# Pair order in a projection stage: three plain pairs in a row, a gate pair behind the shared-key pair, later rotation slots, and query copies ahead of the low keys

## The chip, the core and the metric

The kernel runs on one core of one Trainium2 chip. The metric is the device time of one execution in microseconds. TensorE (PE), VectorE (DVE), ScalarE (ACT), GpSimd (POOL) and SyncE (SP, which only issues transfers here) each run their own program in order and wait for each other on semaphores.

## What is computed

One decoder layer on 4096 tokens of width 1024. The input is normalised, multiplied with one combined projection, and the columns go to three head groups; each group's output is gated, and one output projection, a norm and the residual follow.

```python
u = rms_norm(h, pre_norm[l])
proj = jnp.einsum('bsd,de->bse', u, w_in[l])
qa, ka, va, ga, qb, kb, vb, gb, qc, gc = jnp.split(proj, IN_SPLITS, axis=-1)
qa = apply_partial_rope(...); ka = apply_partial_rope(...)   # group A: banded, window 128, sinks
qb = apply_partial_rope(...); kb = apply_partial_rope(...)   # group B: three dilations
...                                                          # group C: 256 memory tokens
y = jnp.concatenate([oa * silu(ga), ob * silu(gb), oc * silu(gc)], axis=-1)
h = h + rms_norm(jnp.einsum('bse,ed->bsd', y, w_out[l]), post_norm[l])
```

Queries and keys are kept as a high and a low part (`qk_hi`, `qk_lo`), since products are made from three passes of a reduced format: high by high, high by low, low by high.

## The kernel before, in words

The change lies in `project_stage` (lines 57 to 975), the first of the stages. It makes the projection in four quarters of 1024 tokens. Each quarter runs over twelve pairs of 128-column tiles, in the order of `PAIRS` (line 43). A pair is a 2 by 2 block product (two column tiles by two chunks of 512 tokens) made with seven products in place of eight (`NJ = 7`), each of 12 matmuls (lines 837 to 841). Pair g, product j is called slot j of pair g; every engine's program is written as a `slot(g, j)` run over all pairs and products, and work on a pair's results is placed in later slots: slot 7 of a pair is slot 0 of the next.

The kinds of pair: "G" gates (SiLU on ScalarE, one store for each of four blocks), "V" values (turned by TensorE, nine stores for each block), "R" query and key tiles with rotation in all four blocks, "L" the shared-key tile and one plain tile (rotation in blocks "11" and "12", which have 64 rows to rotate and two stores for each part), "P" plain parts, "C" queries of group C. R, L, P and C give a high part (ScalarE, `out`, line 456) and a low part (VectorE, `low`, line 604).

What sets the order:
- `ACT_AT` and `DVE_AT` (lines 149, 150) give the slot in which each block's high and low part is made, in the order "11", "22", "12", "21"; `CROSS_AT` (line 152) the slot of a rotated block's first product with the tables. `rope` (line 642) writes the rotation's instructions out by slot: `shuffle`, `straight`, `across`, `both` (lines 614 to 640).
- Results pass through rings: `out_a` with four buffers for high parts, `out_b` with two for low parts, rotated blocks and copied values. `claim_b` (line 198) waits until the buffer's last store has landed.
- SyncE issues in one queue, slot by slot (line 365): the next pair's weight loads (`next_w`), then the stores due from the slot before (`store_a` at 320 to 336, the value stores at 326 to 333, `store_b` at 342).
- `join` (lines 719, 724) adds partial results on VectorE: step 0 in slot 3, which products 4 and 5 wait for, step 1 in slot 5, which product 6 waits for. `low_w` (557) splits a weight two products ahead.
- x is turned by TensorE in slot 3 of pairs 2 to 9 in the first three quarters (line 811), followed by `keep` (594) in slot 4. `add_u` and `high_u` / `low_u` build the next quarter's operands in the last two pairs. `first_operands` (lines 477, 700) does so for the first quarter within its first pair.
- In the fourth quarter `differ` (line 738, slots `DIFFER_AT`) makes differences of the output weights, which GpSimd stores (946). In the first quarter GpSimd makes the sums of the weights (928 to 939).
- At its end GpSimd waits for the key stores, loads the first queries (959) and keys (967) of group B, the constants (969 to 973), and copies the queries into two more orders (`spread_queries`). All engines then meet at the stage's barrier.

## Time and profile before

| | us |
|---|---|
| median of three runs | 2210.32 (2208.32 to 2212.29) |
| the profiled execution, device time | 2209.57 |
| its span, first to last instruction | 2207.5 |
| PE busy | 2067.1 (94%) |
| DVE busy | 1547.2 (70%) |
| ACT busy | 1352.9 (61%) |
| POOL busy | 112.9 (5%) |

The profile is one execution. Times in it count from the span's first instruction. A row of a window gives its length and then the busy time (and count of instructions) of PE, PEld, DVE, ACT and POOL. PEclk is the granted clock of TensorE as a share of 2.4 GHz. The pairs of the first quarter begin at 33.7 us, those of the second at 314.5, of the third at 561.7 and of the fourth at 808.9; the last product ends at 1071.0. What follows, the three attention groups and the output projection, is not edited.

### The profile page before, as it was taken

How to read it: one execution, taken by the hardware profiler on the slowest of the kernel's cores; microseconds unless marked ns; L12 is line 12 of the kernel's file. 1: busy time of each engine (PE TensorE's matmuls, PEld its weight loads, DVE VectorE, ACT ScalarE, POOL GpSimd, SP SyncE). 2: the span in 40 equal slices, each digit the busy share in tenths (PEclk: the TensorE clock that was granted, in tenths of full speed). 3: DMA queues.
4: the chain of work that ended last, by engine and by line, in shares of the span. 5: the costliest groups of instructions: out<-in, count | busy, mean ns of one | idle time of the engine just before them, and what ended most of it. 6: DMA issues, size and time to landing. Idle time of an engine off the chain costs nothing. (4 is left out here: it accounts for less than half of the span.)

```text
span 2207.5 us, 39338 instructions
## 1 busy us (share of the span) xinstructions
PE 2067.1 (94%) x12892; PEld 1727.5 (78%) x12892; DVE 1547.2 (70%) x4410; ACT 1352.9 (61%) x3520; POOL 112.9 (5%) x116
## 2 busy tenths in 40 slices
PE   5989899999999999998889999999999999899998
PEld 4778678878888788886778887887777878688886
DVE  6464574545664574335489999799699988888887
ACT  6454364544654464333599989899689988533333
POOL 1232310000000000000200000000000000000000
PEclk7999999999999999999889999899899999899999
DMA  4466656766576747577886796696869996355443
GB/s 154 154 210 218 218 197 191 235 195 223 151 232 206 241 150 247 205 230 262 190 159 118 133 173 130 117 177 122 156 140 215 224 237 181 106 172 171 158 163 116
DMA packets 431608, 401.40 MB, mean 182 GB/s; under 512 B 203920, under 2 KB 328976, under 8 KB 426560
## 3 DMA queue, kind: packets, MB, share of 16 engines
q1 hardware_dynamic: 422992, 364.80, 61.9%
q0 software_dynamic: 8432, 34.30, 5.1%
q8 instruction: 97, 1.59, 0.3%
q14 instruction: 87, 0.71, 0.1%
HBM read 255.62 MB, written 143.39 MB: 181 GB/s over the span
## 5 line engine op out<-in xcount | busy, mean ns | idle before, releaser
L839 PE MATMUL p_ps<-p_u_hi,p_w_hi 128*128 128x512 f32 x1344 | 537.6, 400 | 31.3 <-DVE p_ps L719 14.8
L841 PE MATMUL p_ps<-p_u_hi,p_w_lo 128*128 128x512 f32 x1344 | 529.0, 394 | 0.0
L840 PE MATMUL p_ps<-p_u_lo,p_w_hi 128*128 128x512 f32 x1344 | 528.6, 393 | 0.0
L1616 ACT ACTIVATE probs<-probs,a_stat 128x256 f32<-128x256 f32 (+1 forms) x896 | 434.4, 491 | 56.8 <-DVE a_stat L1450 53.8
L557 DVE TENSOR_TENSOR p_w_lo<-p_w_raw,p_w_hi 128x512 fp32r<-128x512 f32 x336 | 240.4, 717 | 325.5 <-ACT p_w_hi L413 323.9
L413 ACT ACTIVATE p_w_hi<-p_w_raw 128x512 fp32r<-128x512 f32 x336 | 210.9, 628 | 332.8 <-PE p_ps L841 320.3
L839 PEld LDWEIGHTS p_ps<-p_u_hi,p_w_hi 128*128 128x128 f32 x1344 | 256.3, 191 | 90.5 <-issue 23.0
L841 PEld LDWEIGHTS p_ps<-p_u_hi,p_w_lo 128*128 128x128 f32 x1344 | 255.5, 190 | 55.0
L1450 DVE CUSTOM_DVE_ANT_0 probs<-a_ps_s,fixed 128x256 f32<-128x256 f32 (+1 forms) x704 | 251.6, 396 | 65.3 <-PE a_ps_s L1349 62.7
L840 PEld LDWEIGHTS p_ps<-p_u_lo,p_w_hi 128*128 128x128 f32 x1344 | 256.5, 191 | 51.2
L1403 PE MATMUL a_ps_o<-a_pT,a_v 128*64 128x128 f32 x3320 | 259.5, 287 | 28.6 <-ACT a_pT L1640 26.8
L1419 PE MATMUL a_ps_t<-fixed,probs 128*128 128x128 f32 x1660 | 261.5, 279 | 6.3 <-ACT a_pT L1640 4.5
L1539 DVE TENSOR_SCALAR probs<-probs,a_coef 128x256 f32<-128x256 f32 (+1 forms) x896 | 263.6, 339 | 3.0
L1403 PEld LDWEIGHTS a_ps_o<-a_pT,a_v 128*64 128x64 f32 x3320 | 183.4, 139 | 86.4 <-ACT a_pT L1640 50.5
L1640 ACT ACTIVATE a_pT<-a_ps_t 128x512 f32<-128x512 f32 (+1 forms) x412 | 230.1, 562 | 20.7 <-PE a_ps_t L1419 20.6
L1348 PE MATMUL a_ps_s<-k_hi,q 128*128 128x256 f32 (+1 forms) x672 | 217.0, 341 | 15.2 <-PEq L267 10.1
L1419 PEld LDWEIGHTS a_ps_t<-fixed,probs 128*128 128x128 f32 x1660 | 197.0, 144 | 14.1 <-DVE probs L1539 7.2
L1349 PE MATMUL a_ps_s<-k_lo,q 128*128 128x256 f32 (+1 forms) x672 | 191.6, 302 | 0.0
L1616 ACT ACTIVATION_READ_ACCUMULATOR probs<-probs,a_stat 128x1 f32 x896 | 176.9, 197 | 0.0
L1348 PEld LDWEIGHTS a_ps_s<-k_hi,q 128*128 128x128 f32 x672 | 137.0, 204 | 44.7 <-issue 33.2
L2223 PE MATMUL f_ps<-f_w_lo,parts_hi 128*128 128x512 f32 x384 | 150.0, 391 | 0.0
L2222 PE MATMUL f_ps<-f_w_hi,parts_hi 128*128 128x512 f32 x368 | 144.5, 393 | 5.7 <-DVE probs L2138 4.1
(202 smaller groups left out, 2757.2 us busy)
## 6 DMA issues: line engine op xcount, KB each, us to landing
p_w_raw<-in_w_in SPq DMA_DIRECT2D x156, 256.0 KB, 3.2
p_w_raw<-scratch_w_s SPq DMA_DIRECT2D x144, 256.0 KB, 3.5
scratch_qk_hi<-p_out_a SPq DMA_DIRECT2D x80, 256.0 KB, 4.0
scratch_qk_lo<-p_out_b SPq DMA_DIRECT2D x80, 256.0 KB, 3.8
a_v<-scratch_v SPq DMA_DIRECT2D x40, 512.0 KB, 7.5
scratch_gate<-p_out_a SPq DMA_DIRECT2D x64, 256.0 KB, 3.8
scratch_v<-p_out_a SPq DMA_DIRECT2D x256, 64.0 KB, 2.3
a_gate<-scratch_gate SPq DMA_DIRECT2D x64, 256.0 KB, 6.5
```

The lines of the kernel that those rows point to most:

```text
L413: nc.scalar.activation(w_hi[:, m % 3, :, :], w_raw[:, entry(j, g), :, :], ACT.Copy).then_inc(w_hi_ready, 1)
L557: nc.vector.tensor_tensor(w_lo[:, m % 3, :, :], w_raw[:, entry(j, g), :, :], w_hi[:, m % 3, :, :].bitcast(F32), ALU.subtract).then_inc(w_l ...
L839: nc.tensor.matmul(bank, hi, u_hi[j][:, k, :], start=j < 2 and k == 0, stop=False, skip_group_check=True)
L840: nc.tensor.matmul(bank, hi, u_lo[j][:, k, :], start=False, stop=False, skip_group_check=True)
L841: last = nc.tensor.matmul(bank, lo, u_hi[j][:, k, :], start=False, stop=k == KH - 1, skip_group_check=True)
L1348: nc.tensor.matmul(out, w, keys_of(keys_hi, u), start=True, stop=False)
L1403: last = nc.tensor.matmul(place_of(ps_o[j * HD:(j + 1) * HD, bank % 2, :], u), v[name][:, half, tile, :], pT[:, e % 4, j, at * P:(at + 1) ...
L1419: last = nc.tensor.transpose(ps_t[:, e % 2, j, at * P:(at + 1) * P], probs[:, s, 2 * e + j, at * P:(at + 1) * P], ident[:])
L1450: last = nc.vector.tensor_tensor_reduce(out=probs[:, s, 2 * slot + j, a:], in0=ps_s[:, slot % NS, j, a:], in1=masks[u.kind][:, a:], scale= ...
L1539: last = nc.vector.tensor_scalar(place, place, coef[:, s, u.column:u.column + 1], None, ALU.mult)
L1616: last = nc.scalar.activation(place, place, ACT.Exp, scale=-1.0, bias=stat[:, s, 0, u.column:u.column + 1], accum_out=stat[:, s, 1, u.colu ...
L1640: nc.scalar.activation(pT[:, e % 4, :, a[0]:], ps_t[:, e % 2, :, a[0]:], ACT.Copy).then_inc(turned_copied, 1)
```

## The change

`PAIRS` puts the third plain pair behind the second (V1 and L each move back by one), exchanges the places of G2 and C, so that L is followed by G2 and C by G3. R's blocks "12" and "21" move one slot later; L's "12" moves three slots later (shuffle 10, products 11, sum 12, high part 13, low part 14) and the low part of its "21" from slot 9 to 10, which exchanges the two blocks' places in the ring. `DIFFER_AT` moves three to five slots earlier. The first quarter's conversions 4 to 6 are spread over slots 2 to 4. GpSimd's waits for keys count R, P and L alone, the query copies stand ahead of the low keys, and SyncE waits at its end for the last low stores.

```diff
-PAIRS = (("G", 0), ("V", 0), ("R", 0), ("G", 1), ("P", 0), ("P", 1), ("V", 1), ("L", 0), ("P", 2), ("C", 0), ("G", 2), ("G", 3))
+PAIRS = (("G", 0), ("V", 0), ("R", 0), ("G", 1), ("P", 0), ("P", 1), ("P", 2), ("V", 1), ("L", 0), ("G", 2), ("C", 0), ("G", 3))
...
-        DIFFER_AT = ((8, 6), (9, 1), (9, 4), (9, 6))
+        DIFFER_AT = ((8, 1), (8, 3), (9, 1), (9, 3))
...
-        ACT_AT = {..., "L": (7, 5, 10, 7), "R": (7, 9, 12, 14), "V": (6, 7, 8, 9)}
-        DVE_AT = {..., "L": (7, 6, 11, 9), "R": (8, 10, 13, 15)}
+        ACT_AT = {..., "L": (7, 5, 13, 7), "R": (7, 9, 13, 15), "V": (6, 7, 8, 9)}
+        DVE_AT = {..., "L": (7, 6, 14, 10), "R": (8, 10, 14, 16)}
-        CROSS_AT = {"R": {"11": 4, "22": 7, "12": 10, "21": 12}, "L": {"11": 4, "12": 8}}
+        CROSS_AT = {"R": {"11": 4, "22": 7, "12": 11, "21": 13}, "L": {"11": 4, "12": 11}}
...
-                    if quarter < 3 and i == 9 and j == 5:
+                    if quarter < 3 and i == 10 and j == 2:
                         sp.wait_ge(rope_step, 24 * (quarter + 1))
                         load_tables(quarter + 1)
...
                 sp.wait_ge(m_stored, 48)
+                for b in range(2):
+                    sp.wait_ge(b_stored[b], stored_before(B_AT, len(B_AT) + (b - len(B_AT)) % 2, 2))
...
-                    for k in {0: (1,), 1: (2, 4), 2: (5,), 3: (6,)}.get(j, ()):
+                    for k in {0: (1,), 1: (2,), 2: (4,), 3: (5,), 4: (6,)}.get(j, ()):
                         high_u(0, k)
...
                     if j == 2:
                         low_u(0, 4)
+                    if j == 3:
                         low_u(0, 5)
-                    if j == 3:
                         add_u(0, "T4")
+                    if j == 4:
                         low_u(0, 6)
...
-                keys_end = max(n for (g, _), n in A_NO.items() if kind_of(g) in DVE_AT) + 1
+                keys_end = max(n for (g, _), n in A_NO.items() if kind_of(g) in "RPL") + 1
...
-                lows_end = max(n for (g, _), n in B_NO.items() if kind_of(g) in DVE_AT) + 1
+                lows_end = max(n for (g, _), n in B_NO.items() if kind_of(g) in "RPL") + 1
...
                     if n:
+                        pool.wait_ge(early.q_loaded, 32)
+                        spread_queries(nc, early.q, early.q_copied)
                         pool.wait_ge(multiplied, NJ * (G - 1) + 1)
...
-                pool.wait_ge(early.q_loaded, 32)
-                spread_queries(nc, early.q, early.q_copied)
```

The lines of `rope` move with the tables above (R: 10 to 13 become 11 to 14; L: 7 to 9 become 10 to 12).

## Rows read from the trace of the kernel before

**Rows 1.** Windows, projection stage: stretch, length, busy us by engine, PEclk, DMA share, GB/s
```profile
33.70:1071.00 1037.30, 989.97 (x4434) 813.71 (x4432) 564.76 (x779) 489.76 (x790) 103.22 (x101) 0.98 0.65 206
```
**Rows 2.** Windows, one pair each: P0; P2 by quarter; C, G2, G1, P1
```profile
395.30:415.23 19.93, 19.93 (x93) 16.59 (x92) 9.50 (x16) 11.68 (x19) 0.53 (x1) 1.00 0.72 226
...
222.25:255.17 32.92, 22.64 (x93) 17.95 (x92) 17.80 (x26) 12.05 (x22) 12.14 (x9) 0.84 0.62 182
476.99:503.22 26.23, 23.02 (x93) 18.80 (x92) 13.51 (x24) 10.57 (x19) 0.53 (x1) 0.87 0.72 222
724.18:750.38 26.20, 21.80 (x93) 17.92 (x92) 13.36 (x24) 10.57 (x19) 0.53 (x1) 0.93 0.72 222
981.69:1010.92 29.23, 22.13 (x85) 17.74 (x84) 12.66 (x22) 8.52 (x15) 0.00 (x0) 0.82 0.66 200
1010.92:1031.73 20.81, 19.32 (x85) 15.69 (x84) 14.93 (x17) 7.38 (x13) 1.82 (x3) 1.00 0.80 293
1031.73:1051.76 20.03, 19.32 (x85) 15.69 (x84) 8.79 (x12) 7.48 (x13) 5.08 (x7) 1.00 0.97 310
...
111.99:140.22 28.23, 22.16 (x94) 17.35 (x92) 22.75 (x32) 13.82 (x23) 13.06 (x9) 0.94 0.57 188
...
922.60:941.64 19.04, 19.04 (x86) 15.77 (x84) 9.24 (x14) 8.46 (x15) 4.18 (x8) 1.00 0.91 345
```
**Rows 3.** Timeline of SyncE, second quarter: start, us, what it issues
```profile
454.43 0.43 SPq L326 DMA_DIRECT2D scratch_v<-p_out_a  x1
...
484.89 1.24 SPq L342 DMA_DIRECT2D scratch_qk_lo<-p_out_b  x2
```
**Rows 4.** Timeline of VectorE, L's "12" by quarter: start, us, [idle before, releaser]
```profile
240.86 0.69 DVE L628 COPY p_out_b<-p_ps 64x512 f32<-64x512 f32 x1 [8.89 <-DMA scratch_qk_lo<-p_out_b]
...
487.94 0.69 DVE L628 COPY p_out_b<-p_ps 64x512 f32<-64x512 f32 x1 [6.18 <-DMA scratch_qk_lo<-p_out_b]
...
995.29 0.69 DVE L628 COPY p_out_b<-p_ps 64x512 f32<-64x512 f32 x1 [8.84 <-DMA scratch_qk_lo<-p_out_b]
```
**Rows 5.** Timeline of VectorE, fourth quarter: the first difference of the output weights
```profile
1010.34 2.29 DVE L738 TENSOR_TENSOR p_spare<-p_raw 128x2048 f32<-128x2048 f32 x1
```
**Rows 6.** Timeline of VectorE, first quarter, in G1
```profile
127.00 0.69 DVE L629 TENSOR_TENSOR p_out_b<-p_ps,p_cos 128x512 f32<-128x512 f32 x1 [1.81 <-DMA scratch_qk_lo<-p_out_b]
...
129.92 1.77 DVE L557 TENSOR_TENSOR p_w_lo<-p_w_raw,p_w_hi 128x512 fp32r<-128x512 f32 x1
...
134.11 1.21 DVE L594 TENSOR_TENSOR p_raw<-p_ps_t,p_gain 128x1024 f32<-128x1024 f32 x1
135.23 0.69 DVE L724 TENSOR_TENSOR p_c<-p_ps,p_p 128x512 f32<-128x512 f32 x1
```
**Rows 7.** Timeline of ScalarE, VectorE and TensorE, first pair
```profile
47.68 1.92 ACT L424 ACTIVATE p_u_hi<-p_raw 128x2048 fp32r<-128x2048 f32 x1 [5.27 <-DVE p_raw L577]
...
49.98 0.62 ACT L413 ACTIVATE p_w_hi<-p_w_raw 128x512 fp32r<-128x512 f32 x1
...
50.63 0.69 DVE L557 TENSOR_TENSOR p_w_lo<-p_w_raw,p_w_hi 128x512 fp32r<-128x512 f32 x1 [2.98 <-ACT p_w_hi L413]
...
66.62 0.47 PE L839 MATMUL p_ps<-p_u_hi,p_w_hi 128*128 128x512 f32 x1 [2.57 <-DVE p_c L724]
```
**Rows 8.** Timeline of GpSimd, end of the stage
```profile
1045.95 0.53 POOL L959 DMA_DIRECT2D q<-scratch_qk_hi  x1 [11.46 <-DMA scratch_qk_lo<-p_out_b]
...
1061.44 2.43 POOL L983 CAST q<-q 128x512 fp32r<-128x512 f32 x4
```
**Rows 9.** The barrier's line: ns min/median/max, first and last start; who waited (us, times)
```profile
L267 POOLq DRAIN  x1: 20507/20507/20507, 1060.1 to 1060.1; - x1
...
  PE a_ps_s L1348: 10.1, 1
```
**Rows 10.** DMA queues from 1046 to 1078 us: packets, MB, share of 16 engines
```profile
q0 software_dynamic: 1600, 5.98, 78.0%
q1 hardware_dynamic: 1202, 2.18, 19.7%
```

More of the change, by code:

```diff
@@ L147, in u_number @@
             return NJ * quarter + (FIRST.index(j) if quarter == 0 else j)
-        ACT_AT = {"G": (4, 5, 6, 7), "C": (4, 5, 6, 7), "P": (4, 5, 6, 7), "L": (7, 5, 10, 7), "R": (7, 9, 12, 14), "V": (6, 7, 8, 9)}
-        DVE_AT = {"C": (5, 6, 7, 8), "P": (5, 6, 7, 8), "L": (7, 6, 11, 9), "R": (8, 10, 13, 15)}
+        ACT_AT = {"G": (4, 5, 6, 7), "C": (4, 5, 6, 7), "P": (4, 5, 6, 7), "L": (7, 5, 13, 7), "R": (7, 9, 13, 15), "V": (6, 7, 8, 9)}
+        DVE_AT = {"C": (5, 6, 7, 8), "P": (5, 6, 7, 8), "L": (7, 6, 14, 10), "R": (8, 10, 14, 16)}
         ROPE = {"R": BLOCKS, "L": ("11", "12")}
-        CROSS_AT = {"R": {"11": 4, "22": 7, "12": 10, "21": 12}, "L": {"11": 4, "12": 8}}
+        CROSS_AT = {"R": {"11": 4, "22": 7, "12": 11, "21": 13}, "L": {"11": 4, "12": 11}}
         COPY_AT = {"11": 4, "12": 6, "21": 7}
@@ L658, in rope @@
                             shuffle(g, "12")
-                        if at == 10:
+                        if at == 11:
                             straight(g, "12")
                             across(g, "12")
-                        if at == 11:
+                        if at == 12:
                             both(g, "12")
                             shuffle(g, "21")
-                        if at == 12:
+                        if at == 13:
                             straight(g, "21")
                             across(g, "21")
-                        if at == 13:
+                        if at == 14:
                             both(g, "21")
@@ L677, in rope @@
                             both(g, "11")
-                        if at == 7:
+                        if at == 10:
                             shuffle(g, "12")
-                        if at == 8:
+                        if at == 11:
                             straight(g, "12")
                             across(g, "12")
-                        if at == 9:
+                        if at == 12:
                             both(g, "12")
```

## The prediction, as it was put on record

> **What bounds the kernel now.** I read the windows by stage first. The projection stage runs from 33.7 to 1071.0 us and TensorE is busy for 990 of its 1037 us [rows 1]; the attention stages behind it are untouched by the change, so only the projection and the hand-over to the first attention stage can move. Inside the projection I cut the span at the first product of each pair. A pair without a transpose of x takes 19.04 us (7 products of 2.72 us), a plain pair with that transpose 19.93 [rows 2]. These are the floor: TensorE never idles in them. What stands above it is one place per quarter, the pair behind the shared-key pair, P2: 32.92, 26.23, 26.20 and 29.23 us in the four quarters, and besides it G1 in the first quarter with 28.23 [rows 2].
>
> Why P2 is long is read from the SyncE queue and VectorE together. SyncE issues the value pair's 36 stores and everything behind them back to back: the first at 454.43, and only at 484.89 does the low store of the shared-key block "11" go out, two issues in 1.24 us, 0.62 each [rows 3]. Nine stores per value block are over 5 us of issue against a product of 2.72 us, so the queue falls behind by design. VectorE meanwhile sits at the block "12": out_b has two buffers, "12" takes the one that "11" held, and its first instruction waits 6.18 us until that store has landed, 8.89 us in the first quarter and 8.84 in the fourth [rows 4]. Behind it in VectorE's order stand the weights' low parts and the join that product 4 of P2 needs. So the wait is a queue's lateness handed on through a two-deep ring, not work.
>
> **The change part by part.** *L's late blocks and the pair behind.* V1 still stands directly ahead of L, so SyncE's order and lateness up to that store stay as they are; I take the landing times from rows 4 unchanged. What changes is what needs the landed buffer: now the low part of "21" in slot 10 (product 3 of the following pair) and not "12" in slot 8 (product 1). The pair behind is a gate pair with no VectorE outputs of its own, and in slot 3 the join for product 4 and one weight split stand ahead of the waiting instruction, so TensorE is held only at product 6, by the join of slot 5. Between the landing and the end of that join VectorE has five instructions of about 0.69 (a low part, a weight split, and the copy and two products of the rotation) [rows 4], the gain product, 1.21, and the join itself, 0.69 [rows 6]: 3.4 + 1.2 + 0.7 = 5.3 us.
> - Second quarter: the buffer is free 487.94 - 476.99 = 10.95 us into the following pair [rows 2, 4]; 10.95 + 5.3 = 16.3. Product 6 of a 19.93 us pair starts at 19.93 - 2.72 = 17.2. The margin is 0.9 us, so nothing is held and 26.23 becomes 19.93: -6.3. The third is the same, 26.20 to 19.93: -6.3.
> - First quarter: 240.86 - 222.25 = 18.6 into the pair; + 5.3 + 2.72 = 26.6 in place of 32.92: -6.3.
> - Fourth quarter: 995.29 - 981.69 = 13.6. There is no gain product, but the fourth of the output-weight differences stands in the same slot 3, 2.29 us [rows 5]: 5.3 - 1.21 + 2.29 = 6.4, + 13.6 + 2.72 = 22.7 in place of 29.23: -6.5. The differences leave the two pairs behind, which stand at 20.81 and 20.03 against 19.04 [rows 2]: -2.8. Sum -9.3. Against it, the four 1 MB stores of the differences now go out while SyncE is behind with the value stores; how far this delays the landing no row shows. Bounds: nothing, or the 8.84 - 6.18 = 2.7 us by which the fourth quarter's wait already exceeds the second's [rows 4]. Nearest is the middle, 1.3: -8.
>
> *R's late blocks one slot later.* In the three later quarters the pair behind R has no stall to remove. In the first, VectorE waits 1.81 us for the same kind of store, and then meets GpSimd's weight sums: three instructions of the 1.77 kind (one is shown) where others take 0.69, all ahead of the join at 135.23 that TensorE waits for [rows 6]. One slot later the wait falls behind the landing, and what is queued between it and the join shrinks to work that is done before the sums begin: 1.81 + 3 x 1.08 = 5.0 us off G1's 28.23. Bounds: 1.8 (the wait alone) and 8.3 (all of 28.23 - 19.93); I take -5.
>
> *First conversions spread.* ScalarE converts operand 4 (from 47.68) ahead of the copy of product 1 and of a weight, which comes at 49.98; VectorE had idled 2.98 us for that weight [rows 7]. After the change that weight comes before, VectorE goes on at 47.65 with the weight, then waits for operand 4 until 47.68 + 1.92 = 49.6, 1.3 us: 2.98 - 1.3 = 1.7 us earlier, and this carries to the last product at 66.62, which waits for VectorE [rows 7]. The first join also comes ahead of one operand subtraction. Bounds 0 and 3; I take -2.
>
> *Moves that cost nothing by these rows.* C goes into a place without the transpose and G2 into one with it: 0.89 changes place. C's four low parts (2.8 us of VectorE) now lie beside the next quarter's two 2.3 us subtractions in a pair of 19 us; VectorE is busy 13 to 18 us in the pairs that stall and less elsewhere, so TensorE covers it; without that cover it is 2.8 us a quarter. The rotation tables are loaded three SyncE slots later, behind a rotation that ended four slots before; behind them in the queue are only weights due a whole pair later. SyncE's new wait at its end has nothing behind it but the stage's barrier.
>
> *The hand-over.* The last product of the stage ends at 1071.0 [rows 1] and TensorE then idles 10.1 us at the stage's barrier. GpSimd's drain, from 1060.1 for 20.5 us, ends at 1080.6 [rows 9]: the barrier waits for GpSimd's own transfers, which began at 1045.95, as soon as the last low store had landed [rows 8], 25 us ahead of the stage's end. From there to 1078 the 16 DMA engines are full: GpSimd's queue takes 78.0% of 32 us, 25 us, and SyncE's 19.7%, 6.3 us for 2.18 MB [rows 10]. After the change the condition ends with L, whose last low part is written in the first slot of C: 38 us (two pairs of 19.04) less some 3.4 to that instruction and some 3.5 to the landing, so 31 us ahead of the end. But C's eight stores, three weights and four gate stores, 3.75 MB or 3.75 x 6.3 / 2.18 = 10.8 us, now share the engines: 25 + 10.8 - 31 = 4.8 us behind the end, in place of 1078 - 1071 = 7. That is -2.2, with bounds 0 and 8 (the drain no longer last); I take -2. The query copies ahead of the low keys add a wait for the query loads, with the low keys and the constants queued behind it on GpSimd; four high-key loads are already in the transfer queue by then, and cover it. Without that cover it costs the copies' time, 2.43 us for four of the five [rows 8]. The five copies now run beside C's low parts; a VectorE instruction that meets GpSimd took 1.77 in place of 0.69 [rows 6], so at most 5 x 1.1 us of VectorE time, off TensorE's path. The Trainium skill, SBUF — State Buffer, "SBUF: two separate sides", calls this port an exclusive lock where the loser is blocked for the whole instruction; the trace agrees, the 1.77 is a 0.69 behind a piece of GpSimd work, and the rule speaks against moving copies forward beside VectorE work.
>
> **The sum.** First quarter -2 - 5 - 6.3, second -6.3, third -6.3, fourth -8, hand-over -2: -35.9 us. From the profiled execution, 2209.57 (its span of 2207.5 and 2.1 around it): 2173.7. The three runs have their median 0.75 higher, so 2174.
>
> **The rivals.**
> - *The wait moves with the block.* "21" waits for the same store, and the margin of 0.9 us is thin. It decides from 0.9 us on: if the store lands 3 us later, the middle quarters are held 2.1 each and the outer ones 3 each, 10 in all; with 5 us 18 in all: 2185 to 2192, middle 2189. For it: the issues stand back to back with no spare time [rows 3]. Against it: nothing is added to SyncE ahead of that store.
> - *Everything comes clear.* The fourth quarter comes down to 19.04 in all three pairs (-13) and the barrier no longer waits for GpSimd (-8): -47, 2163.
> - *The hand-over gains nothing*, since the earlier loads only share full engines: +2, 2176. The full 32 us of rows 10 speak for it. The Trainium skill, DMA: Bandwidth & Descriptors, "Issuing engines are not separate DMA queues", says so as a rule: transfers of all issuers run on the same 16 engines and interleave.
> - *The change does not do what it says*: another ring wait ends last at the same length and the time stays at 2208 to 2212.
> - *Slower.* R's "21" is multiplied one slot later, and ScalarE's copy in slot 1 of the pair after next overwrites its bank: two products of lead, 5.4 us. From a VectorE delay of 5.4 us on, TensorE waits. With a delay like the 8.89 of rows 4, 3.5 us in each quarter, 14, and with L's waits only moved: 2224. Against it: R's pairs are at their floor in three quarters.
>
> **Chances.** Forecast 0.52, hand-over without gain 0.10, wait moves 0.17, all clear 0.12, no effect 0.04, slower 0.05. Range 2158 to 2191: it takes in the forecast with its bounds, the clear case and most of the moved wait. A measurement tells about 0.2% (4.4 us) from no change: faster 0.91, same 0.04, slower 0.05.
>
> **What would show it.** Right: the pair behind L near 20 us in the middle quarters and 23 to 27 in the outer ones, the block "12" there without a wait, a short wait before L's "21" low part, G1 of the first quarter near 23, GpSimd's first query load about 31 us ahead of the stage's end. Wrong: a pair behind L over 23 us in the middle quarters, a new stall in C or R, or a drain that ends as late as now.

## The result, and the profile of the changed kernel

The changed kernel takes 2192.57 us (median of five runs) beside 2212.09 us for the kernel before, measured with it: a ratio of 0.992, with a 95% interval of 0.9894 to 0.9945. It is faster, by about half of what was forecast: 2174 us was predicted, with a range that ended at 2191. One run of the experiment with the differences in V1 took 6885 us, three times as long as its fellows, and the time given for that experiment is the median of the other three.

In the two profiled executions the span goes from 2207.5 to 2191.9 us, 15.6 us. Cut as in the prediction, at the first product of each pair, that is:

| stretch | before, us | after, us | forecast | measured |
|---|---|---|---|---|
| first quarter | 280.8 | 284.1 | -13.3 | +3.3 |
| second quarter | 247.2 | 241.2 | -6.3 | -6.0 |
| third quarter | 247.2 | 241.6 | -6.3 | -5.6 |
| fourth quarter | 262.1 | 260.7 | -8 | -1.4 |
| TensorE's gap at the hand-over | 10.1 | 4.4 | -2 | -5.7 |
| behind it | 1126.5 | 1126.3 | 0 | -0.2 |

The middle quarters and the hand-over did what was expected of them or more. The first and the fourth quarter did not. The windows of the changed kernel, with the columns of [rows 1, 2], in this order: in the first quarter G1, P1, the gate pair G2 behind L, and G3; G2 in the second and third quarter; G2, C and G3 in the fourth.

```profile
111.00:132.14 21.14, 20.56 (x93) 16.44 (x92) 18.23 (x28) 13.23 (x22) 11.43 (x9) 1.00 0.60 205
152.07:178.03 25.96, 22.90 (x93) 18.72 (x92) 11.99 (x17) 9.53 (x17) 6.77 (x6) 0.87 0.63 209
239.78:270.13 30.35, 23.26 (x93) 18.18 (x92) 18.64 (x23) 12.62 (x21) 12.73 (x8) 0.90 0.56 161
289.58:317.77 28.19, 21.48 (x86) 17.26 (x85) 17.30 (x16) 14.23 (x17) 2.49 (x3) 0.88 0.63 207
500.21:520.34 20.13, 20.13 (x94) 16.52 (x92) 12.14 (x21) 11.06 (x18) 0.00 (x0) 1.00 0.74 218
741.41:761.98 20.57, 20.22 (x94) 16.52 (x92) 11.84 (x21) 11.06 (x18) 0.00 (x0) 1.00 0.69 215
992.37:1021.50 29.13, 21.73 (x86) 17.45 (x84) 14.88 (x20) 8.52 (x15) 1.27 (x2) 0.83 0.81 272
1021.50:1040.72 19.22, 19.22 (x85) 15.91 (x84) 8.53 (x12) 7.48 (x13) 8.29 (x11) 0.99 0.84 212
1040.72:1061.30 20.58, 19.50 (x85) 15.50 (x83) 6.98 (x10) 6.33 (x11) 7.18 (x11) 1.00 1.03 299
```

Beside [rows 2] the reader is to see four things. G1 of the first quarter is cleared, 28.23 to 21.14, more than was asked. But P1, two pairs behind it, is now at 25.96 where it was 20.3, and G3 at 28.19 where it was 19.5: two stalls that the kernel before did not have. The pair behind L is clear in the middle quarters, and hardly shorter than before in the first (32.92 to 30.35) and the fourth (29.23 to 29.13). And PEclk, the granted clock, is below 0.95 in just the pairs that stall.

**Where the first quarter's stalls come from.** SyncE, GpSimd, VectorE and ScalarE around P1 (starts at 152.07), then SyncE, GpSimd and VectorE around G3 (starts at 289.58); start, us, and in brackets the idle time before and what ended it:

```profile
144.43 0.32 SPq L336 DMA_DIRECT2D scratch_qk_hi<-p_out_a  x1
153.29 0.33 SPq L278 DMA_DIRECT2D p_w_raw<-in_w_in  x1
...
151.47 1.75 POOL L942 TENSOR_TENSOR p_w_raw<-p_w_raw 128x512 f32<-128x512 f32 x1
...
164.18 0.69 DVE L606 TENSOR_TENSOR p_out_b<-p_ps,p_out_a 128x512 f32<-128x512 f32 x1 [5.30 <-DMA scratch_qk_lo<-p_out_b]
...
164.97 1.15 ACT L439 ACTIVATE p_spare<-p_spare,p_ss 128x1024 f32<-128x1024 f32 x1 [5.46 <-DVE p_ss L589]
...
277.32 0.46 SPq L298 DMA_DIRECT2D p_cos<-in_cos  x1
...
278.41 0.36 SPq L278 DMA_DIRECT2D p_w_raw<-in_w_in  x1
...
284.83 1.56 POOL L931 TENSOR_TENSOR p_w_raw<-p_w_raw 128x512 f32<-128x512 f32 x1 [16.73 <-DMA p_w_raw<-in_w_in]
...
291.57 0.33 SPq L278 DMA_DIRECT2D p_w_raw<-in_w_in  x1
...
303.09 0.69 DVE L606 TENSOR_TENSOR p_out_b<-p_ps,p_out_a 128x512 f32<-128x512 f32 x1 [5.98 <-DMA scratch_qk_lo<-p_out_b]
```

In the first quarter alone GpSimd makes four sums of weights for each pair, in the weights' own buffers. A weight load that overwrites one waits in SyncE's queue until the fourth sum is done, and the sums in turn wait for weights that SyncE loads. So SyncE stands still from 144.75 to 153.29, until the last sum ends at 153.22, with P0's low stores queued behind it; VectorE then waits for a buffer of out_b (5.30 us at 164.18). Behind that in its order stands a small step of the norm of x, for which ScalarE waits (164.97), and TensorE stands 3.1 us for ScalarE's x before it can turn it. The same happens up to 291.57 with C's low stores, and costs G3; there TensorE waits 6.7 us for VectorE's join itself.

**Where the fourth quarter's stall comes from.** SyncE's first value store of V1, two groups of four such stores, and L's block "11"; then VectorE at L's "21", the last difference, and the join that TensorE waits for. The last three lines are SyncE in the kernel before: the first value store of V1, the second group of four, and L's block "11":

```profile
970.65 0.43 SPq L326 DMA_DIRECT2D scratch_v<-p_out_a  x1
...
973.17 2.45 SPq L333 DMA_DIRECT2D scratch_v<-p_out_a  x4
...
986.18 3.59 SPq L333 DMA_DIRECT2D scratch_v<-p_out_a  x4
...
1006.90 1.23 SPq L342 DMA_DIRECT2D scratch_qk_lo<-p_out_b  x2
...
1009.98 0.69 DVE L606 TENSOR_TENSOR p_out_b<-p_ps,p_out_a 128x512 f32<-128x512 f32 x1 [7.19 <-DMA scratch_qk_lo<-p_out_b]
1010.59 2.28 DVE L741 TENSOR_TENSOR p_raw<-p_raw,p_spare 128x2048 f32<-128x2048 f32 x1
...
1015.42 0.68 DVE L727 TENSOR_TENSOR p_c<-p_ps,p_p 128x512 f32<-128x512 f32 x1
```
```profile
959.97 0.43 SPq L326 DMA_DIRECT2D scratch_v<-p_out_a  x1
...
968.17 4.30 SPq L333 DMA_DIRECT2D scratch_v<-p_out_a  x4
...
991.89 1.24 SPq L342 DMA_DIRECT2D scratch_qk_lo<-p_out_b  x2
```

From the first value store to the end of the "11" store SyncE needs 37.5 us (970.65 to 1008.13). It needed 33.2 before (959.97 to 993.13). Two things are longer in it. Five value stores take 1.0 to 1.5 us each where the others take 0.4 to 0.6, two of them in the second group shown; they come within 5 us of GpSimd's issues of the 1 MB stores of the differences (979.60, 985.60). That these lengthen them is not shown: the kernel before has one value store of 2.45 us, in the group at 968.17, with no such store near. And SyncE waits for VectorE's low parts of weights, which stand behind the differences of 2.3 us each.

**What a stall costs behind it.** Two windows of the fourth quarter's G2, the stall at product 6 and the product itself:

```profile
1006.00:1016.20 10.20, 2.85 (x13) 2.03 (x11) 6.17 (x8) 0.70 (x2) 0.72 (x1) 0.78 0.87 300
1016.20:1021.50 5.30, 5.26 (x13) 4.13 (x13) 1.79 (x3) 2.19 (x4) 0.00 (x0) 0.50 0.87 273
```

TensorE idles 7.40 us, and the product behind that runs at a granted clock of 0.50, the 1.2 GHz level: 5.26 us in place of 2.72. In the first quarter the products behind the three stalls take 4.77 (P1), 5.25 (G2) and 4.95 us (G3). So each such stall costs 2.0 to 2.5 us more than its own length, and the prediction's sums had 2.72 for this product everywhere. The Trainium skill, TensorE: Matmul & The Clock Gate, section "HAM oscillation — how this bites in real kernels", describes this: TensorE waits for transfers, falls to the half clock, and the next work starts at it. The trace agrees as to the clock, with the 5.26 us, though what TensorE waits for here is VectorE.

### The profile page after: what moved, and what is told of

It is laid out like the page before. It is cut to its first block and busy times, and to the rows that moved or that the text cites. A ratio compares the mean times of both kernels' runs of the same rounds, so it can differ in the third digit from the quotient of the medians.

```text
span 2191.9 us, 39339 instructions
## 1 busy us (share of the span) xinstructions
PE 2066.0 (94%) x12892; PEld 1727.6 (79%) x12892; DVE 1554.9 (71%) x4410; ACT 1352.7 (62%) x3520; POOL 114.3 (5%) x116
## 5 line engine op out<-in xcount | busy, mean ns | idle before, releaser
L842 PE MATMUL p_ps<-p_u_hi,p_w_hi 128*128 128x512 f32 x1344 | 537.6, 400 | 37.1 <-DVE p_c L727 19.7
L1641 ACT ACTIVATE a_pT<-a_ps_t 128x512 f32<-128x512 f32 (+1 forms) x412 | 228.8, 559 | 20.7 <-PE a_ps_t L1420 20.5
L1349 PEld LDWEIGHTS a_ps_s<-k_hi,q 128*128 128x128 f32 x672 | 136.3, 203 | 37.4 <-issue 27.8
```

Source lines behind the costliest of these rows:

```text
L842: nc.tensor.matmul(bank, hi, u_hi[j][:, k, :], start=j < 2 and k == 0, stop=False, skip_group_check=True)
L1349: nc.tensor.matmul(out, w, keys_of(keys_hi, u), start=True, stop=False)
```

## The experiments

Each is the changed kernel with one edit, or with several where that is said, beside runs of the kernel before on the same chip; times are medians, and the interval is that of the ratio. The kernel before took 2212 us beside the changed kernel and 2205 to 2206 on the chips of the experiments, so these are compared by their ratios and by the pairs in their profiles. Each profile is one execution.

### First quarter: R's blocks in their old slots

```diff
-        ACT_AT = {"G": (4, 5, 6, 7), "C": (4, 5, 6, 7), "P": (4, 5, 6, 7), "L": (7, 5, 13, 7), "R": (7, 9, 13, 15), "V": (6, 7, 8, 9)}
+        ACT_AT = {"G": (4, 5, 6, 7), "C": (4, 5, 6, 7), "P": (4, 5, 6, 7), "L": (7, 5, 13, 7), "R": (7, 9, 12, 14), "V": (6, 7, 8, 9)}
-        CROSS_AT = {"R": {"11": 4, "22": 7, "12": 11, "21": 13}, "L": {"11": 4, "12": 11}}
+        CROSS_AT = {"R": {"11": 4, "22": 7, "12": 10, "21": 12}, "L": {"11": 4, "12": 11}}
...
```

VectorE's low parts of R and its rope steps go one slot back with them.

> The changed kernel with R's blocks back in their old slots, nothing else undone. Theory: in the first quarter SyncE's queue and GpSimd's weight sums, which wait for each other, run late after the first value pair, and TensorE pays for that lateness once, wherever the next VectorE ring wait ends it. Then G1 of the first quarter is 28 us again (it was 28.2 before, 21.1 in the changed kernel), P1 falls from 26.0 back to about 20.3, and the quarter keeps its length of 284 us within 3; the other quarters stay within 0.5 us. Rival: the wait that R's later slots remove is a gain of its own, and P1's long pair comes from elsewhere (the order of pairs, the first pair's conversions). Then G1 is longer by 7 us and P1 stays at 26, so the quarter is 291 us.

Measured: 2196.86 us, ratio 0.9957 (0.9942 to 0.9971). G1 and P1 of the first quarter:

```profile
111.37:139.49 28.12, 22.41 (x93) 17.51 (x92) 22.75 (x32) 13.80 (x23) 12.87 (x9) 0.94 0.55 189
159.45:179.72 20.27, 20.16 (x93) 16.52 (x92) 10.18 (x16) 9.53 (x17) 6.10 (x5) 1.00 0.68 231
```

With G1's stall back, P1's is gone. The 28.12 of G1 give SyncE and GpSimd the time to catch up, and what is saved there is in part paid two pairs later. How much varies: in five kernels with the same first quarter (the changed one and those that edit only what comes after it) P1 takes 21.7 to 26.0 us and the quarter 277.5 to 284.1, against 285.4 here. So of the 7 us that R's move takes from G1, 1.5 to 5.7 come back at P1, 3.3 in the mean. The changed kernel's own profile is the dearest of the five: 2.0 of its 5.7 are the product behind P1's stall at the half clock (4.77 us), which takes 2.84 where P1 is at 21.7. The result lies between theory and rival: the move has a gain of its own, 3.8 us in the mean of the five, beside the 5 forecast, and the totals (0.9957 here, 0.992 for the changed kernel) lean the same way. The fourth quarter is not within the 0.5 us expected: it is 1.3 longer, and the gap behind it 1.8 shorter.

### First quarter: a slot's stores ahead of its weight load

```diff
+                    first = g < NP and all(kind_of(of) != "V" for of, _ in highs)
+                    if first:
+                        for of, which in highs:
+                            store_a(of, which)
+                        for of, which in lows:
+                            store_b(of, which)
                     if g < G:
                         if j == 0:
                             next_w(6, g + 1)
...
+                    if not first:
+                        for of, which in highs:
...
```

Here highs and lows are the blocks that are due in the slot.

> The changed kernel, where SyncE in the first quarter issues the stores that are due in a slot ahead of the slot's weight load, except value stores. Theory: the low stores stand behind a weight load that waits for GpSimd's sums, and that wait, not the issuing itself, is what VectorE's ring waits end on in P1 (5.7 us over a plain pair) and G3 (8.7 us). Then both fall to about 20 us, G2 (30.4) falls by a few us, and the first quarter of 284 us loses 10 to 16 us: about 2180. Rival: SyncE's time for issuing is full after each value pair whatever the order in a slot; then the long pairs move by one place but the quarter stays within 4 us of 284.

Measured: 2181.06 us, ratio 0.988 (0.9857 to 0.9903); the first quarter takes 273.6 us. P1, G2 and G3:

```profile
152.13:173.44 21.31, 20.17 (x93) 16.52 (x92) 12.89 (x17) 9.53 (x17) 8.26 (x7) 1.00 0.63 223
235.17:264.20 29.03, 22.43 (x93) 17.51 (x92) 18.93 (x23) 12.62 (x21) 12.57 (x8) 0.94 0.61 181
283.25:307.30 24.05, 20.91 (x85) 16.83 (x84) 18.39 (x16) 14.12 (x17) 3.40 (x3) 0.93 0.64 214
```

G3's stall is halved, and P1's is down to 1.3 us; of the two G3's is the clear one, as G3 takes 27.6 to 28.2 in the five kernels with the first quarter of the changed one, and P1 takes 21.7 in one of them too. The quarter is 3.9 to 10.5 us shorter than theirs. The low stores were late because they stood behind a load that waited for GpSimd, not because they had to be. G2 behind L stays at 29: its store stands behind the value pair's 36, which this edit leaves where they are.

### First quarter: the rotation tables later

```diff
-                    if quarter < 3 and i == 10 and j == 2:
+                    if quarter < 3 and i == 11 and j == 3:
```

> The changed kernel with SyncE's two rotation tables loaded in slot 3 of the quarter's last pair in place of slot 2 of the pair before it. Theory 1 (the tables share the DMA engines with the weight that GpSimd's sums of the last pair wait for: it was issued at 278.41 and landed at 284.76, 6.4 us, where such a load takes about 3; the sums ended at 291.5, SyncE stood behind them with C's low stores, and TensorE paid 8.2 us in the last gate pair): that pair of the first quarter comes down from 28.2 to about 25, and the time by 3 us from the changed kernel's 2193. Theory 2 (the sums are late because SyncE was already late with that weight; the tables are covered, as the prediction had it): 28.2 stays, and so does the time, within 1 us.

Measured: 2187.99 us, ratio 0.9913 (0.9879 to 0.9946). The total cannot tell 3 us, but the pair can; G3 of the first quarter:

```profile
286.69:311.54 24.85, 20.65 (x85) 16.67 (x84) 16.12 (x16) 14.12 (x17) 0.57 (x1) 0.93 0.81 267
```

28.19 to 24.85, as theory 1 has it; the five kernels with the first quarter of the changed one have 27.6 to 28.2. The place of the two loads, which the prediction took for free, costs 3.3 us: issued at 277.32 and half a us later, they share the DMA engines with the weight issued at 278.41, on which GpSimd's sums wait until 284.83.

### First quarter: three stores for a value block

In place of nine stores a value block has three; two of the orders of scratch_v are then written in plain order.

```diff
...
+                        if g // NP in (0, 1, 2, 3):
+                            for order in ("v4", "v1"):
+                                dst = sc[order][at:at + CHUNK, cols].rearrange("(t p) n -> p t n", p=P)
+                                sp.dma_start(dst, tiles).then_inc(a_stored[n % 4], 16)
+                            return
                         for e in range(4):
...
```

> The changed kernel with three stores for each block of values in place of nine: the two reordered copies of the values are written in plain order, by one store each with the same bytes, so the values that groups A and B read are in another order than they should be. Theory: the lateness that TensorE pays for is SyncE's issuing of 36 value stores (about 21 us a value pair). With 12 it is some 7 us, and all long pairs go: G1, P1, G2 and G3 of the first quarter are near 20 us, G2 of the fourth under 23, and the projection ends 25 to 35 us earlier than in the changed kernel. Rival: GpSimd's sums and the weight loads set the first quarter; then it stays over 275 us with its long pairs, and only the fourth quarter gains.

Measured: 2167.75 us in two runs, ratio 0.982 (0.9787 to 0.9853); first quarter 269.8, fourth 250.2. P1, G2 and G3 of the first:

```profile
151.08:171.64 20.56, 20.16 (x93) 16.52 (x92) 10.26 (x16) 9.53 (x17) 6.10 (x5) 1.00 0.69 231
233.38:253.48 20.10, 20.10 (x93) 16.52 (x92) 14.22 (x22) 10.64 (x18) 6.45 (x4) 1.00 0.65 195
272.52:303.63 31.11, 22.39 (x85) 17.70 (x84) 19.84 (x17) 14.59 (x18) 4.59 (x4) 0.84 0.57 197
```

P1 and both pairs behind L (20.10 here, 19.4 in the fourth quarter) are within 0.6 us of their floor: those stalls are the value pairs' issues, since the bytes are the same and only the stores are fewer. G3 is not; it grows to 31.11. So its stall has another origin, C's low stores behind the load that waits for the sums (SyncE waits 10.5 us for GpSimd there).

### First quarter: the three together

> The first quarter's three suspects removed together: three stores for a value block in place of nine (two of the orders of scratch_v are then written in plain order, so part of the output is not the reference's), each slot's stores ahead of its weight load in the first quarter, and the rotation tables in slot 3 of the last pair. Theory 1 (value pairs' issues make the stalls in P1 and behind L; C's low stores behind the weight that waits for GpSimd's sums, and the tables beside that weight, make the one in G3): all three pairs come to their floor, P1 20.0 to 20.6, G2 about 20, G3 19.5 to 21, and the first quarter to 258 to 260 us, of which 16 above the later quarters' 242 are the first pair; the fourth quarter stays at about 250; time about 2156 us. Theory 2 (GpSimd's sums themselves are too slow for the pace, and the lateness only moves on): some pair of the first quarter still stalls by 5 us or more, and the quarter stays at 265 or above.

Measured: 2158.82 us, ratio 0.9783 (0.9753 to 0.9813). P1, G2, G3 and the whole first quarter, and SyncE's waits for GpSimd's sums over that quarter, first here, then in the changed kernel (us in total, times, longest):

```profile
150.32:170.29 19.97, 19.97 (x93) 16.60 (x92) 10.23 (x16) 9.65 (x17) 6.17 (x5) 1.00 0.66 235
232.10:253.37 21.27, 20.26 (x94) 16.52 (x93) 14.66 (x22) 11.05 (x18) 6.02 (x4) 1.00 0.61 190
272.72:292.45 19.73, 19.32 (x85) 15.69 (x84) 15.70 (x16) 13.99 (x17) 0.57 (x1) 1.00 0.89 303
33.77:292.45 258.68, 247.10 (x1106) 202.77 (x1105) 164.84 (x205) 130.78 (x206) 74.60 (x53) 0.97 0.61 202
```
```profile
SPq L286 <- POOL p_w_raw L956: 34.7, 9, 10.7
```
```profile
SPq L286 <- POOL p_w_raw L942: 73.4, 11, 8.5
```

The quarter falls from 284.1 to 258.7, within the 258 to 260 of theory 1, and no pair behind the first stands more than 1.4 us above its length in the later quarters. GpSimd's sums are fast enough; what the quarter lost was the queue's.

### Fourth quarter: the differences in V1

```diff
-        DIFFER_AT = ((8, 1), (8, 3), (9, 1), (9, 3))
+        DIFFER_AT = ((6, 5), (7, 1), (7, 4), (7, 6))
```

> The changed kernel with the four differences of the output weights in slots (6,5), (7,1), (7,4) and (7,6), ahead of the value stores' rush, and with no difference left behind L's low part. Theory: in the fourth quarter the four 1 MB stores and the 2.3 us subtractions make SyncE 4 us later (from its first value store to the end of the low store of L's 11 it needs 37.5 us in place of 33.2), and a fourth 2.3 us stands between the landing and the join. Then G2 of the fourth quarter falls from 29.1 to 19 to 22 us, and the kernel gains 7 to 10 us over the changed one, about 2184. Rival: the fourth quarter's wait is SyncE's value stores alone, as in the kernel before; then G2 stays at 26 us or more.

Measured: 2188.20 us, ratio 0.9917 (0.9888 to 0.9945). V1 and G2 of the fourth quarter, and VectorE at the third difference:

```profile
946.94:971.59 24.65, 21.68 (x94) 17.67 (x92) 13.85 (x15) 7.43 (x14) 2.00 (x3) 0.93 0.72 255
991.73:1015.45 23.72, 20.89 (x85) 16.84 (x84) 10.57 (x18) 8.52 (x15) 0.00 (x0) 0.93 0.77 235
```
```profile
963.80 2.29 DVE L741 TENSOR_TENSOR p_spare<-p_raw,p_spare 128x2048 f32<-128x2048 f32 x1 [4.36 <-DMA scratch_w_sums<-p_raw]
```

G2 gives 5.4 us, and V1 takes 4.8 of them: the third difference waits 4.36 us for the stores of the first two. The mechanism was right and the place was not.

### Fourth quarter: the differences earlier still

```diff
-        DIFFER_AT = ((8, 1), (8, 3), (9, 1), (9, 3))
+        DIFFER_AT = ((6, 2), (6, 4), (7, 2), (7, 4))
```

> The changed kernel with the four differences of the output weight in slots 2 and 4 of P2 and 2 and 4 of V1 of the fourth quarter, ahead of V1's stores, so that no difference stands in the gate pair behind L and no wait of VectorE for a difference's own store is left in V1. Theory 1 (their 1 MB stores slow SyncE's issues beside them, and one stands between the landing and the join): the low store of L's block 11 ends about 35 us behind V1's first store in place of 37.5, the join follows its landing by 3.9 us in place of 6.1, the gate pair falls from 29.1 to 22 to 24, V1 stays at 19.9, the quarter falls from 260.7 to about 255, and the time by about 6 us. Theory 2 (V1's 36 stores alone make that store late, and the differences cost only their 2.3 us in the chain): the gate pair falls to 26.5 to 27, and the time by 2 to 3 us.

Measured: 2183.67 us, ratio 0.9882 (0.9839 to 0.9926); the fourth quarter takes 251.6 us. G2, SyncE's first value store and its "11" store, and VectorE at "21" and at the join:

```profile
989.50:1008.71 19.21, 19.21 (x85) 15.69 (x84) 10.57 (x18) 8.52 (x15) 0.00 (x0) 1.00 0.73 231
```
```profile
967.90 0.51 SPq L326 DMA_DIRECT2D scratch_v<-p_out_a  x1
...
998.55 1.23 SPq L342 DMA_DIRECT2D scratch_qk_lo<-p_out_b  x2
...
1001.83 0.69 DVE L606 TENSOR_TENSOR p_out_b<-p_ps,p_out_a 128x512 f32<-128x512 f32 x1 [1.90 <-ACT p_out_a L456]
...
1005.07 0.68 DVE L727 TENSOR_TENSOR p_c<-p_ps,p_p 128x512 f32<-128x512 f32 x1
```

More than theory 1 asked: SyncE needs 31.9 us where it needed 37.5, the landing is no longer what "21" waits for, the chain to the join is 3.9 us where it was 6.1, and the stall is gone, with its half-clock product: 29.13 to 19.21. P2 pays 1.1 us for it (20.13). So the differences and their stores, where they stood, were worth 9.9 us of G2, of which the prediction had 2.3 in the chain and 1.3 for the queue. The 5.6 us of SyncE's own are not parted further by the runs: its waits for VectorE's weights in that stretch fall from 4.8 us to 0.8, and the five value stores of 1.0 to 1.5 us in the changed kernel are some 3.5 above the others; the two together are more than the 5.6. Which of the two parts of a difference, its 2.3 us on VectorE or its 1 MB store, does more is open.

The Trainium skill, Perfetto Trace Analysis, section "What 'DMA-bound' means", names an issuing engine whose track is solid with transfers as a bound of its own. The trace agrees as to SyncE, and adds that such a track is not of one length: 31.9 or 37.5 us for the same issues.

### Hand-over: GpSimd's loads wait for C again

```diff
-                keys_end = max(n for (g, _), n in A_NO.items() if kind_of(g) in "RPL") + 1
+                keys_end = max(n for (g, _), n in A_NO.items() if kind_of(g) in DVE_AT) + 1
-                lows_end = max(n for (g, _), n in B_NO.items() if kind_of(g) in "RPL") + 1
+                lows_end = max(n for (g, _), n in B_NO.items() if kind_of(g) in DVE_AT) + 1
```

> The changed kernel, but GpSimd's first loads of the attention stage wait for the last store of all rotated and converted pairs again, C's among them. Theory 1 (the barrier between the stages waits for GpSimd's transfers, so what counts is how early they begin; C's last low part is now written in the first slots of the last pair and lands some 13 us ahead of the projection's end, in place of 25 us before the change): they begin about 19 us later than in the changed kernel, at some 13 us ahead of the end, TensorE's gap at the hand-over grows from 4.4 to 18 to 23 us, and the time rises by 14 to 19 us, to about 2210. Theory 2 (something else holds the barrier, and the early loads only share full engines): the gap stays between 4 and 10 us, and the time within 6 us.

Measured: 2208.52 us, ratio 0.9996 (0.9975 to 1.0018). GpSimd's first load and TensorE's wait at the barrier, first here, then in the changed kernel:

```profile
1046.89 0.53 POOL L962 DMA_DIRECT2D q<-scratch_qk_hi  x1 [34.18 <-DMA scratch_qk_lo<-p_out_b]
```
```profile
PE a_ps_s L1349 <- PEq L267: 21.3, 1, 21.3
```
```profile
1028.69 0.53 POOL L962 DMA_DIRECT2D q<-scratch_qk_hi  x1 [14.80 <-DMA scratch_qk_lo<-p_out_b]
```
```profile
PE a_ps_s L1349 <- PEq L267: 4.4, 1, 4.4
```

The gap follows the start of the loads: 11.3 us ahead of the stage's end (1058.2) gives 21.3, 32.6 us ahead (1061.3) gives 4.4, and the 25 of the kernel before [rows 8] gave 10.1. Without this part the whole change is worth nothing: with C moved next to the end, the old condition costs as much as the rest brings.

### Hand-over: the query copies last

```diff
-                        pool.wait_ge(early.q_loaded, 32)
-                        spread_queries(nc, early.q, early.q_copied)
                         pool.wait_ge(multiplied, NJ * (G - 1) + 1)
...
+                pool.wait_ge(early.q_loaded, 32)
+                spread_queries(nc, early.q, early.q_copied)
```

> The changed kernel with the query copies back behind the constants, at the end of GpSimd's program. Theory 1 (the hand-over is bound by the transfers, and the copies' place is covered, as the prediction had it): gap of 4.4 us and time stay, within 1 us. Theory 2 (the copies ran for nothing in the stretch where GpSimd waited, and now stand behind the constants): the gap or the first attention stage grows by their time, some 2 to 3 us.

Measured: 2190.14 us, ratio 0.9927 (0.9899 to 0.9956). The gap is 1.7 us and the last pair 23.6 us long in this execution, together 25.3; in the changed kernel 4.4 and 20.6, together 25.0. The copies' place is worth nothing that can be seen; a stage that ends later meets the barrier with a shorter gap.

### First pair: the conversions in their old places

```diff
-                    for k in {0: (1,), 1: (2,), 2: (4,), 3: (5,), 4: (6,)}.get(j, ()):
+                    for k in {0: (1,), 1: (2, 4), 2: (5,), 3: (6,)}.get(j, ()):
```

VectorE's part goes back with it.

> The changed kernel with the first pair's conversions in their old places (operands 2 and 4 in slot 1 on ScalarE; low parts 4 and 5 in slot 2, T4 and 6 in slot 3 on VectorE). Theory 1 (the prediction's mechanism at half its size, as the changed kernel's first pair shows: 37.3 to 36.4): the first pair takes 37.3 again and the time rises by 1 us. Theory 2 (the mechanism at its forecast size, with the rest lost elsewhere in the pair): it rises by 2 us. Theory 3 (no effect of its own, since the pair also waits for the first loads): it stays at 36.4 within 0.3.

Measured: 2191.41 us, ratio 0.9934 (0.9917 to 0.9951). The second pair begins at 70.9 us; it begins at 70.03 in the changed kernel and at 71.0 in the one before. The first pair takes 37.1 us here, 37.3 before, and 35.7 to 36.8 in the changed kernel and the experiments that keep the new places, so the edit brings some 1 us, theory 1. The total cannot tell it.

### The cures together

Stores first in the first quarter, the tables later, and the differences in P2 and V1; then the same with stores first in the fourth quarter too.

> Three cures together in the changed kernel: in the first quarter each slot's stores ahead of its weight load (value pairs left as they are), the rotation tables in slot 3 of the last pair, and the differences in slots 2 and 4 of P2 and of V1. If the three cures act in different places, they add: in the first quarter P1 about 21, G2 about 29, G3 20 to 21, 270 in all; the fourth quarter 251.6; the hand-over 5.5: about 2169 to 2171 us. If the lateness that one cure removes is only passed on to the next wait (in the first quarter to G2, in the fourth to the hand-over), the first quarter stays at 273 or the gap grows to 10, and the time at 2176 or more.

> The three cures, and in the fourth quarter too each slot's stores ahead of its weight load, value pairs left as they are. L's low stores then leave some 2 us earlier, behind fewer weights. Theory 1 (GpSimd's transfers of the hand-over take 37 us from their first load, whatever the stage does, and begin when L's last low part has landed): the gap falls by 1 to 2 us against the three cures, and so does the time. Theory 2 (the weights are now late): a pair of the fourth quarter grows, and nothing is gained.

Measured: 2172.39 us, ratio 0.9852 (0.9832 to 0.9873), and 2170.76 us, ratio 0.9845 (0.9832 to 0.9859). Both beat both kernels. Of the first, the first and the fourth quarter:

```profile
33.80:302.30 268.50, 250.56 (x1107) 203.91 (x1106) 169.32 (x205) 130.58 (x206) 77.14 (x53) 0.97 0.60 195
785.40:1038.10 252.70, 249.58 (x1121) 205.41 (x1119) 127.29 (x177) 104.64 (x175) 22.16 (x33) 1.00 0.77 244
```

The cures add, as they act in different places: 284.1 to 268.5 and 260.7 to 252.7. Stores first in the fourth quarter too bring nothing that can be seen: GpSimd's loads begin at 1006.1 and 1006.5. What is left of the first quarter is G2 behind L, 27.8 and 26.1 us in the two, for which the value stores would have to be fewer. G3 is at 19.6 in the first and at 23.1 in the second, with the same first quarter, so its stall is not surely gone.

## Why the prediction was wrong, step by step

The step that failed most is "Moves that cost nothing": the new places of C and of the tables were put at nothing and cost 8.2 us in the first quarter. Next to it, the delay of the landing in the fourth quarter was put at 1.3 us and was 4.0, a half-clock product behind each stall was in no sum, and the gain at G1 was taken as kept.

- **The middle quarters: right**, in size too. -6.0 and -5.6 against -6.3, with the pair behind L at 20.13 and 20.57. The margin of 0.9 us is as thin as it was called: in the experiments that leave the value stores as they are, the pair takes 20.0 to 21.1. The rival that the wait moves with the block fell there.
- **First conversions: right mechanism, half the size.** -1.0 against -2.
- **R's blocks in the first quarter: the pair was right, the quarter only in part.** G1 gave 7.1 us where 5 were forecast. What failed is that a stall of TensorE was taken for lost time that can all be removed where it stands. SyncE and GpSimd were late together, and G1 was where TensorE paid for it; with less paid there, P1 stood 5.7 us above the kernel before. That leaves 1.4 of the forecast 5 in this profile; in the five kernels with this first quarter it is 3.8 in the mean.
- **L in the first quarter: a term mis-sized.** 30.35 us against the forecast 26.6. The landing came 0.9 us later (259.29 - 239.78 = 19.5 in place of 18.6), the chain from there to the product was 5.6 in place of 5.3, and the product behind the stall ran at half the clock, 5.25 in place of 2.72: 0.9 + 0.3 + 2.5 = 3.7.
- **"Moves that cost nothing": wrong, and the largest miss.** C was costed as VectorE time, and the tables as loads with nothing urgent behind them. But C now stands where its low stores queue behind a load that waits for GpSimd's sums for the last pair, and the tables stand ahead of the weight that those sums wait for. G3 grew by 8.7 us, 3.3 of it the tables'. The order of the stores was worth 4.1 of it by itself, and both cures together 8.6 in one execution and 5.1 in another; no run puts C back into its old place. The weights behind the tables were indeed due a whole pair later for TensorE, but GpSimd's sums waited for one of them. The prediction named SyncE's queue, and did not follow what SyncE itself waits for. Two readings beside it are off as well: the tables stand four slots later, not three, and VectorE's 13 to 18 us in the pairs that stall are 12.7 to 22.8 in [rows 2], where a pair of 20.8 us has 14.9.
- **The fourth quarter: the mechanism right, the differences mis-sized.** The landing came 17.6 us into the pair (1009.98 - 992.37) in place of 13.6, of which 1.3 was allowed and at most 2.7 thought possible. The chain to the product was 6.3 as forecast (6.4), and the half-clock product cost 2.5 here too. C and G3 behind it stand 0.2 and 1.3 us higher than forecast. In all 2.7 - 0.1 + 2.5 + 1.5 = 6.6, which is what is missing.
- **The hand-over: right in kind, better in size.** The loads began 32.6 us ahead of the end (31 forecast), and the last of them landed 1.7 us behind it, not 4.8: from first load to last landing it was 34.3 us where 25 + 10.8 = 35.8 were forecast, and they began 1.6 earlier. The rival that gave it nothing fell with the run that made the loads wait for C again.
- **The sum.** 16.6 us were missed in the first quarter (the conversions 1.0, R's blocks 3.6, L 3.7, C and the tables 8.2: the 8.7 at G3 less 0.5 in the pair ahead of it), 6.6 in the fourth, 1.0 in the middle ones, and 3.9 gained at and behind the hand-over: -35.9 + 16.6 + 6.6 + 1.0 - 3.9 = -15.6, the difference of the spans. No rival had the first quarter's form: the nearest, a wait that moves with the block, came near the time (2185 to 2192) by another path.

## What to carry to other kernels

When one queue feeds two engines that wait for each other, a stall on the critical engine may in part be only the place where their lateness is paid: before a stall is counted as gain, look at how late that queue is at the next ring's wait, and at the one after. Of a step that is moved in a queue, ask not only what stands behind it but what the queue stands still for there. And work placed beside a queue that already issues back to back, a long operation on the engine that frees its buffers and a transfer of 1 MB, costs far more than its own time; here the place was worth 10 us of a 29 us pair.

## What was not expected of the hardware

- The same issues on SyncE, from V1's first value store to L's "11" store, took 31.9 us with the four 1 MB stores gone to earlier slots, 33.2 in the kernel before, and 37.5 with three of these stores issued among them.
- Each of the four stalls shown of the changed kernel (TensorE idle for 3.1 to 7.4 us) was followed by a product at a granted clock of 0.50 to 0.54, 4.8 to 5.3 us in place of 2.72, so these waits cost 2.0 to 2.5 us beyond themselves.
- The first attention product starts 2.6 us after GpSimd's last transfer has landed (1063.02 and 1065.63; 1078.43 and 1081.04 before; the same 2.6 with GpSimd's loads waiting for C), though GpSimd has by then stood in its drain for 16.3 and 20.5 us with nothing more to issue. With the query copies last it was 3.4.
